# Pass A of a token mixer in another order: forget, query, gate, value, with outputs gated ahead of their root

### What is the reference?

```python
f = lb + (1.0 - lb) * jax.nn.sigmoid(fa)
o_a, s_a_new = gated_recurrence(silu(qa), 1.0 - f, ia, log(f), s_a)   # ia: values
o_a = o_a * rsqrt(mean(square(o_a), -1) + NORM_EPS) * a_norm_g
o_a = o_a * silu(ga)
...
# gated_recurrence, for each chunk of tokens
b = cumsum(logf)
q_dec, k_dec, k_to_end = q * exp(b), k * exp(-b), k * exp(b_last - b)
intra = where(causal, q_dec @ k_dec.T, 0) @ v
inter = q_dec @ s
s = exp(b_last) * s + k_to_end.T @ v
o = intra + inter
```

### What does the change do?

The products of pass A come in the order forget, query, gate, value, and the weights are loaded in that order. ScalarE evicts all gates in slots 8 to 11; logarithms, scans, exponentials and keys stand beside the value slots 12 to 15, the last head's in slot 0 of the next block. Scores move to slots 2 to 5, states to 4 to 7, outputs to 8 to 11, means to 12 to 15 (11 to 14 in block 4). A new step `gate` multiplies an output bank by gain and gate into the gate's own tile once the square is made; the norm then only multiplies that by the root. Gates have two sets of tiles and squares and roots four buffers each in pass A, the new ones in the half of hT that pass B fills later. The eight sample units of pass A, before in slots 5, 8, 11, 14 of blocks 1 and 2, are spread over blocks 1 to 3. The core of the diff (`it` is the block, `u` the slot, `j = it - 1` the block of tokens being mixed):

```diff
-GROUPS = {"A": "fqvg", "B": "vkqg"}
+GROUPS = {"A": "fqgv", "B": "vkqg"}
...
+SAMPLE_AT = {"A": ((1, 8), (1, 10), (2, 0), (2, 6), (2, 8), (2, 10), (3, 0), (3, 7)),
+             "B": tuple((it, u) for it in (5, 6) for u in (5, 8, 11, 14))}
...
     j = it - 1
     if j >= 0:
-        if u < 4:
-            out += [("kv", j, u), ("sc", j, u)]
-        if it in (1, 5) and u == 3:
+        if (it, u) in ((1, 6), (5, 3)):
             out.append(("ssc", pass_of(it)))
-        if it in (1, 5) and u == 4:
+        if (it, u) in ((1, 7), (5, 4)):
             out.append(("sintra", pass_of(it)))
-        if it == 7 and u == 4:
-            out.append(("smu", "B"))
-        if it in (3, 7) and u == 6:
-            out.append(("sms", pass_of(it)))
         if pass_of(j) == "A":
-            at = {5: ("o", j, 0), 6: ("o", j, 1), 7: ("ms", j, 0), 8: ("ms", j, 1), 10: ("o", j, 2), 11: ("o", j, 3),
-                  12: ("ms", j, 2), 13: ("ms", j, 3)}
-            out += [at[u]] if u in at else []
+
+            if 4 <= u < 8:
+                out.append(("kv", j, u - 4))
+            if 2 <= u < 6:
+                out.append(("sc", j, u - 2))
+            if 8 <= u < 12:
+                out.append(("o", j, u - 8))
+            if (it, u) == (3, 11):
+                out.append(("sms", "A"))
+            first = 12 if it < 4 else 11
+            if first <= u < first + 4:
+                out.append(("ms", j, u - first))
         else:
+            if u < 4:
+                out += [("kv", j, u), ("sc", j, u)]
+            if it == 7 and u == 4:
+                out.append(("smu", "B"))
+            if it == 7 and u == 6:
+                out.append(("sms", "B"))
             at = {5: [("o", j, 0)], 6: [("o", j, 1), ("ctr", j, 0)], 7: [("ctr", j, 1), ("ms", j, 0)], 8: [("ms", j, 1)],
                   10: [("o", j, 2)], 11: [("o", j, 3), ("ctr", j, 2)], 12: [("ctr", j, 3), ("ms", j, 2)], 13: [("ms", j, 3)]}
             out += at[u] if u in at else []
-        if it in (1, 2, 5, 6):
-            for q in range(4):
-                i = 4 * (it in (2, 6)) + q
-                if u == (5, 8, 11, 14)[q]:
-                    out += [("inter", pass_of(it), i), ("skv", pass_of(it), i, 0)]
-                if u == (5, 8, 11, 14)[q] + 1:
-                    out.append(("skv", pass_of(it), i, 1))
+        p = pass_of(it)
+        for i, at in enumerate(SAMPLE_AT[p]):
+            if (it, u) == at:
+                out += [("inter", p, i), ("skv", p, i, 0)]
+            if (it, u) == (at[0], at[1] + 1):
+                out.append(("skv", p, i, 1))
...
+        hB = hT[:].rearrange("p a b -> p (a b)")[:, 4 * NTOK:8 * NTOK]
+        SGS = [SG, hB[:, 0:4096].bitcast(F32).rearrange("p (h t) -> p h t", h=4)]
+        ob += [hB[:, 4096 + i * 1024:5120 + i * 1024].bitcast(F32) for i in range(2)]
+        rs += [hB[:, 6144 + i * 1024:7168 + i * 1024].bitcast(F32) for i in range(2)]
...
+        def depth(w):
+
+            return 4 if (w[1] if w[0] == "sms" else pass_of(w[1])) == "A" else 2
+
+        def sg_of(j):
+            return SGS[j % 2] if j < 4 else SG
...
-                        e.wait_ge(s["mix"], MSN["ms", j - 1, idx] + 1)
-                    dst = SG[:, idx, :]
+                    back = 2 if j <= 4 else 1
+                    if j >= back:
+                        e.wait_ge(s["mix"], MSN["ms", j - back, idx] + 1)
+                    dst = sg_of(j)[:, idx, :]
...
+                    if 1 <= it < 5 and u == 0:
+                        exps(j, 3)
+                        if j:
+                            root(("ms", j - 1, 3))
+                        if it == 1:
+                            ln_s()
+                    if 1 <= it < 5 and u == 1:
+                        turn_keys(j, 1)
+                        if it == 1:
+                            exps_s()
+                            turn_sample("A")
                     if it < 4:
-                        if u < 4:
-                            tanh_f(it, u)
-                        if 4 <= u < 8:
-                            silu_q(it, u - 4)
-                        if it == 0 and u == 3:
-                            tanh_f(0, "s")
-                        if it == 0 and u == 7:
-                            silu_q(0, "s")
-                    if it in (3, 7) and u == 5:
-                        square(("sms", pass_of(it)))
-                    if 0 <= j < 4:
-                        if u in (6, 7):
-                            square(("ms", j, u - 6))
-                        if u == 8:
-                            if it == 3:
-                                root(("sms", "A"))
-                            root(("ms", j, 0))
-                            root(("ms", j, 1))
-                        if u in (11, 12):
-                            square(("ms", j, u - 9))
-                        if u in (13, 14):
-                            root(("ms", j, u - 11))
+                        if u < 12:
+                            (tanh_f, silu_q, silu_g)[u // 4](it, u % 4)
+                        if it == 0 and u in (3, 7, 11):
+                            (tanh_f, silu_q, silu_g)[u // 4](0, "s")
+                    if (it, u) == (3, 10):
+                        square(("sms", "A"))
+                    if (it, u) == (7, 5):
+                        square(("sms", "B"))
+                    if 0 <= j < 4 and 8 <= u < 12:
+                        square(("ms", j, u - 8))
...
                     if it < 4:
-                        if u == 8:
+                        if u == 12:
                             ln_f(it, 0)
                             ln_f(it, 1)
-                        if u == 9:
+                            if it == 3:
+                                root(("sms", "A"))
+                        if u == 13:
                             exps(it, 0)
                             ln_f(it, 2)
-                        if u == 10:
+                        if u == 14:
                             exps(it, 1)
                             ln_f(it, 3)
-                        if u == 11:
+                        if u == 15:
                             exps(it, 2)
-                        if u == 12:
-                            exps(it, 3)
-                            if it == 0:
-                                ln_s()
-                        if u == 13:
                             turn_keys(it, 0)
-                            if it == 0:
-                                exps_s()
-                        if u == 15:
-                            turn_keys(it, 1)
-                            if it == 0:
-                                turn_sample("A")
-                    elif it < 8:
+                    if it < 4 and j >= 0 and u in (13, 14, 15):
+                        root(("ms", j, u - 13))
+                    if it == 4 and u in (12, 13):
+                        root(("ms", j, u - 12))
+                    if it == 4 and u == 14:
+                        root(("ms", 3, 2))
+                        root(("ms", 3, 3))
...
+            def gate(j, h):
+
+                e.wait_ge(s["sq"], MSN["ms", j, h] + 1)
+                e.wait_ge(s["ea"], EV[j, "g", h][1])
+                e.scalar_tensor_tensor(out=sg_of(j)[:, h, :], in0=o_bank(("o", j, h))[:], scalar=tc("ag")[:, h:h + 1], in1=sg_of(j)[:, h, :],
+                                       op0=ALU.mult, op1=ALU.mult).then_inc(s["nrm"], 1)
...
                 if j < 4:
-                    e.tensor_tensor(out=hT[:, h, t0:t0 + 512], in0=rs[n % 2][:], in1=SG[:, h, :], op=ALU.mult).then_inc(s["mix"], 1)
+                    e.wait_ge(s["nrm"], ON["o", j, h] + 1)
+                    e.tensor_tensor(out=hT[:, h, t0:t0 + 512], in0=sg_of(j)[:, h, :], in1=r[:], op=ALU.mult).then_inc(s["mix"], 1)
...
+                    if 1 <= it < 5 and u == 0:
+                        qk(j, 3)
+                        if j:
+                            norm(("ms", j - 1, 2))
+                    if 1 <= it < 5 and u == 1:
+                        if j:
+                            norm(("ms", j - 1, 3))
+                        if it == 1:
+                            scan_s()
+                            qk_s()
+                    if it < 4 and 12 <= u:
+                        v_evict(it, u - 12)
+                        if it == 0 and u == 15:
                             v_evict(0, "s")
...
+                    if 0 <= j < 4 and 9 <= u < 13:
+                        gate(j, u - 9)
+                    if (it, u) in ((3, 13), (7, 8)):
                         norm_s(pass_of(it))
-                    if 0 <= j < 4:
-                        if u in (8, 9):
-                            norm(("ms", j, u - 8))
-                        if u == 13:
-                            norm(("ms", j, 2))
-                        if u == 15:
-                            norm(("ms", j, 3))
+                    if 0 <= j < 4 and u in (14, 15):
+                        norm(("ms", j, u - 14))
+                    if it == 4 and u == 15:
```

(102 more changed lines are left out.)

1 line of the change is left out of this document (added).

### Where does the old version spend its time?

One profiled execution on the slowest core, in us unless ns is written; L12 is line 12 of the kernel. 1 busy time (PEld: TensorE's weight loads), 2 busy tenths in 40 slices (PEclk: granted clock), 3 DMA queues, 4 the chain that ended last, 5 costly groups with the idle time before them and its releaser, 6 DMA issues.

```text
span 1274.3 us, 17492 instructions; the slowest of 8 cores (1260.4 to 1274.3 us)
## 1 busy us (share of the span) xinstructions
PE 1012.7 (79%) x5186; PEld 486.9 (38%) x5186; DVE 712.2 (56%) x1260; ACT 341.5 (27%) x584; POOL 317.0 (25%) x267
## 2 busy tenths in 40 slices
PE   1848586768888985155799999999999998998874
PEld 0424242324434432022344544534454453433431
DVE  0256666567677764073687534444343444777864
ACT  0333334345565564011111111111111111222221
POOL 3342444200143100442222420123003000333332
PEclk9869697989999988586899999999999999999987
DMA  6662545412042200885454740054104000233322
GB/s 177 185 154 83 139 143 143 126 33 59 22 133 92 75 17 9 264 211 128 132 158 135 183 138 1 22 177 137 62 1 154 1 5 13 65 87 89 87 79 66
DMA packets 94587, 126.95 MB, mean 100 GB/s; under 512 B 57632, under 2 KB 63136, under 8 KB 94496
## 3 DMA queue, kind: packets, MB, share of 16 engines
q1 hardware_dynamic: 40608, 112.45, 28.2%
q10 hardware_dynamic: 53888, 13.38, 6.4%
HBM read 94.61 MB, written 17.83 MB: 88 GB/s over the span
## 4 chain that ended last, share of the span: by engine, by line
PE 37%; DVE 7%; DMA 7%; issue 3%; POOL 3%; ACT 2%; ACTq 1%; DVEq 0%; SPq 0%; POOLq 0%
PE psb L1361 11%; PE psb L1367 11%; PE psb L1381 10%; DMA hT<-hb 2%; PE psb L1400 2%; PE psb L1343 2%; DVE st L1521 2%; DVE R L1537 2%; POOL rs L1621 2%; DVE R L1559 2%; DMA stage<-w_out 2%; DMA h2T<-hb 1%; ACT hb L1451 1%; DMA xsl<-xp 1%; DMA stage<-wu 1%
## 5 line engine op out<-in xcount | busy, mean ns | idle before, releaser
L1361 PE MATMUL psb<-hT,wgs 128*128 128x512 bf16 (+2 forms) x880 | 184.8, 354 | 35.4 <-DMA hT<-hb 35.2
L1381 PE MATMUL psb<-wds,actb 128*128 128x512 bf16 x748 | 179.2, 379 | 6.4 <-DVE R L1559 6.2
L1367 PE MATMUL psb<-hT,wus 128*128 128x512 bf16 (+2 forms) x880 | 182.2, 351 | 0.0
L1548 DVE TENSOR_TENSOR actb<-sgt,psb 128x512 bf16<-128x512 f32 (+2 forms) x110 | 66.7, 606 | 206.0 <-PE psb L1367 194.6
L1467 ACT ACTIVATE sgt<-psb 128x512 f32<-128x512 f32 (+2 forms) x110 | 58.6, 533 | 393.7 <-PE psb L1361 384.9
L1559 DVE TENSOR_TENSOR R<-psb,R 128x512 f32<-128x512 f32 x204 | 137.0, 688 | 34.6 <-PE psb L1381 26.1
L477 PE MATMUL psb<-xTb,wA 128*128 128x512 bf16 x384 | 107.8, 437 | 58.5 <-POOL wA L224 32.4
L1361 PEld LDWEIGHTS psb<-hT,wgs 128*128 128x128 bf16 x880 | 86.5, 99 | 121.5 <-issue 42.7
L1367 PEld LDWEIGHTS psb<-hT,wus 128*128 128x128 bf16 x880 | 86.9, 99 | 78.5 <-issue 4.9
L1381 PEld LDWEIGHTS psb<-wds,actb 128*128 128x128 bf16 x748 | 71.9, 98 | 92.7 <-issue 14.5
L1400 PE MATMUL psb<-w,h2T 128*128 128x512 bf16 x272 | 74.8, 424 | 38.1 <-DMA h2T<-hb 38.1
(11 more groups left out here) (154 smaller groups left out, 1301.4 us busy)
## 6 DMA issues: line engine op xcount, KB each, us to landing
stage<-wl SPq DMA_DIRECT2D x32, 512.0 KB, 4.5
stage<-wd SPq DMA_DIRECT2D x22, 512.0 KB, 4.7
stage<-wg SPq DMA_DIRECT2D x20, 512.0 KB, 4.6
stage<-wu SPq DMA_DIRECT2D x20, 512.0 KB, 5.4
stage<-xT SPq DMA_DIRECT2D x16, 512.0 KB, 6.2
xsl<-xp SPq DMA_DIRECT2D x16, 512.0 KB, 4.1
yp<-R SPq DMA_DIRECT2D x16, 512.0 KB, 2.9
wB<-sa SPq DMA_DIRECT2D x8, 512.0 KB, 5.3
```

Source lines behind the costliest of these rows:

```text
L1361: r = e.matmul(ps[B_G][:, 0:n], lhsT=wgs[G % 2][:, k, hs(c)], rhs=hT[:, k, t0:t0 + n], start=(k == 0), stop=(k == 7))
L1367: r = e.matmul(ps[bank][:, 0:n], lhsT=wus[G % 2][:, k, hs(c)], rhs=hT[:, k, t0:t0 + n], start=(k == 0), stop=(k == 7))
L1381: r = e.matmul(ps[B_D[q]][:], lhsT=actb[(G * NB + b) % 2][:, c, hs(t - BTILES[b][0])], rhs=wds[G % 2][:, c, half(q)], start=(c == 0), stop ...
L1548: e.tensor_tensor(out=actb[(G * NB + b) % 2][:, c, 0:n], in0=sgt[m % 2][:, 0:n], in1=ps[u_bank(G, m)][:, 0:n], op=ALU.mult).then_inc(s["ac ...
```

### What were the times without the change?

| | us |
|---|---|
| median of 3 runs (lowest, highest) | 1276.77 (1275.37, 1279.85) |
| the profiled execution's own time | 1275.8 |
| its span on the profiled (slowest) core | 1274.3 |
| TensorE matmuls busy | 1012.7 (79% of the span) |
| VectorE busy | 712.2 (56%) |
| ScalarE busy | 341.5 (27%) |
| GpSimd busy | 317.0 (25%) |

### What was predicted before the run?

VectorE's work, about 43 us per block, was the floor; new blocks were put at 50 us against 61.6. Three blocks save 35 us, block 0's stop some 11, less 4: net -42 us, 1235 us, range 1218 to 1260.

### Faster or slower?

About level: a run takes 0.43% more time than it did.

The changed kernel takes 1282.53 us (median of 20 runs) against 1277.56 us for the kernel before on the same chips: ratio 1.0043, 95% interval 1.0026 to 1.006. The forecast was 1235 us, so some 47 us that it counted on are missing. The profiled execution took 1281.58 us, its span on the slowest core is 1280.0 us.

What follows compares the result with a forecast made beforehand.

Steps and rivals of the forecast that it cites:

- the value stage: Last four slots of each new block: about 20 us, bounded by VectorE's scans, keys, values and norms.
- the first twelve slots: Slots 0 to 11 of each new block: twelve slots at about 2.5 us, 30 us.
- The stop at the end of block 0: TensorE's 16.93 us stop shrinks by some 11 us; block 1's inputs and the sample's own chain still hold it.
- The 4 us taken off: Allowance for sample units two slots apart waiting for states, and pass A's leftovers in pass B's first block: 4 us.
- The forecast way to a slower time: Value stage keeps the 26 us chain, sample waits eat the rest: blocks 65 us, about 1287 us; slower 0.09.

### Why was the prediction wrong?

The forecast was 1235 us, faster by 42 us; measured were 1282.53 against 1277.56 us, slower by 5. Two terms of its sum failed, by 47.8 us together. The first is the value stage, a block's last four slots, in which TensorE makes the value products: moving the means (matmuls that average an output's squares) beside these products closed a ring of waits through the queues of three engines and one PSUM bank, so that the value stages of blocks 1 to 3 took 80.8 us where 60 had been forecast. The runs show this cause, and that opening the ring gives some 17 us. The second is the first twelve slots of the same blocks, 117.0 us where 90 had been forecast: 90 us is about what TensorE's matmuls alone take there, so the forecast left no room for waits. Some 6 us of this is shown to come from sample units (the work on the sample sequences' states) that wait for their states; the rest is read from the trace alone. A longer first block of pass B came on top.

**The stop at the end of block 0.** Forecast to shrink by 11 us, with block 1's inputs still holding it; block 1 began 14.0 us earlier, and where TensorE had stopped for 16.93 us it now waited 6.35 us for the cast of block 1's inputs. This term was right in its reason and near in size.

**The value stage, "about 20 us, bounded by VectorE".** This step failed. It summed VectorE's work and did not follow the program order of the other queues. The means share one bank, so each waits for the logarithm with which ScalarE begins the root of the mean before. On ScalarE that root stands behind the logarithm of the forget gate of a later head. That logarithm needs a buffer that is free when VectorE has made the keys of an earlier head. VectorE makes those keys after evicting the next value product, and TensorE makes that product after the mean. One round took 9.8 us per head, in which VectorE waited 4.5 to 4.9 us for the product, ScalarE 6.0 us for the keys and TensorE 4.4 to 4.8 us for the root. The stages took 25.7, 24.6 and 30.5 us. Two different edits that open this ring show it. With each mean one slot later, behind the next value product, the stages took 17.7, 16.1 and 20.0 us and the kernel 1264.91 us, ratio to the kernel before 0.9908 (0.9876 to 0.9941). With one mean in four in another bank, and the order untouched, they took 21.3, 20.6 and 26.5 us and the kernel 1268.67 us, ratio 0.9958 (0.9934 to 0.9983). In block 2 the chain from the first logarithm to the last keys took 26.1 us in the changed kernel and 20.4 with the means later (184.19 to 204.57 us), 6 us of it beside the next block's forget products (from 198.35 on). So the 20 us of the forecast were the right size for the stage once the ring was open, though with the means later part of its work stood beside the next block's forget products, which grew by about 4 us in blocks 2 and 3.

The Trainium skill, "Perfetto Trace Analysis", section Optimizing Tensor Performance, asks that independent matmul groups rotate through different PSUM banks, so that the evacuation of one overlaps the matmuls of the next; the run with the second bank agrees, at 12.4 us over three stages. The Trainium skill, "PSUM — Partial Sum Buffer", section Engine vs sequencer instructions, says that ScalarE's and VectorE's queues are strictly first in, first out and that matmuls run in program order; the trace agrees, since in each round three engines sat idle at the head of their queues with ready work of other heads behind it.

**The stop's price at half clock.** The ring costs TensorE twice: after each wait a mean's matmul pair took 2.05 us in place of 1.02, and a value product up to 3.51 us in place of 1.89. In block 2's value stage the granted clock was 0.72 of full speed, between the levels of 1.2 and 2.4 GHz; with the means later it was 0.89 there.

**Twelve slots at 2.5 us, 30 us.** This step failed too, and it cost the sum more than the ring did. It was stated without a row, and about right for block 3 alone (31.9 us); block 1 took 38.3 us and block 2 46.8 us. On the slowest core TensorE's matmuls by themselves were busy for 30.8, 30.8 and 27.3 us of these slots, at granted clocks of 0.90, 0.89 and 1.00, and its waits took 7.0, 16.0 and 4.2 us. The longest wait of block 1, 3.2 us, was for the masked scores of VectorE. Block 2 holds four sample units, three of them two slots apart, and TensorE waited 5.4 us for GpSimd's cast of a state and 4.0 us, in two waits, for the values that GpSimd masks for one sequence. With the units spread 2, 3 and 3 over the blocks, these slots took 36.5 us in block 2 and 36.5 in block 3, and the kernel 1274.9 us, ratio 0.9992 (0.997 to 1.0014), about 6 us below the changed kernel. The 4 us taken off for sample waits and for pass B's first block together were too few.

**Pass B's first block.** It took 60.5 us against 53.4. Its key stage took 19.3 against 10.5 us and its gate stage 18.3 against 12.5, while values and queries got shorter. What either place costs the kernel was not settled: with scores and states earlier the key stage fell to 12.9 us but the value stage rose by 4.0 (kernel 1281.54 us, ratio 1.0037, as the changed one); with means and roots two slots earlier the gate stage fell to 11.4 us but the query stage rose by 4.6 (kernel 1277.83 us, ratio 1.0002, 0.9977 to 1.0027, which just overlaps the changed kernel's interval, so that a gain of some 5 us is likely but its size is not shown).

**The sum.** From the forecast of -42 us: +20.8 for the value stages, +27.0 for the first twelve slots (117.0 against 90), +3.1 for pass B's first block (7.1 against the 4 us taken off), -3.0 for block 0: +5.9 us, and +5.0 were measured. Some 17 us were taken back by opening the ring and 6 by spreading the sample units.

**The forecast way to a slower time** (a value stage that keeps the whole 26 us chain of logarithm, scan, exponentials and keys, sample waits that eat the rest, blocks of 65 us, 1287 us) is close to what happened: blocks 1 to 3 took 64.0, 71.4 and 62.4 us. Of its two reasons the sample waits were seen; the chain was not the limit, the ring was. It had been given a chance of 9%.

With later means, wider sample units and block 4's earlier scores and states together the kernel took 1252.58 us, ratio 0.9833 (0.9782 to 0.9884). Its first twelve slots still took 38.4, 41.1 and 39.1 us, 28.6 us over the forecast, and on its slowest core TensorE's matmuls were busy for 30.3, 31.3 and 30.5 us of them. So what lies between this time and 1235 us stands mainly in waits in these slots, on VectorE's masked scores and sample states among others; no run took them away.

### What carries over to other kernels?

When work is moved between slots, walk the wait that each instruction meets at the head of its queue, round all engines, until it leads back to where it began: a ring costs the sum of its parts per turn, however idle each engine looks. A single buffer (here one bank for all means) between two engines that also wait for each other elsewhere is where such rings close; placing the consumer's input one slot behind the work that must not wait, or giving it a second buffer, opens it. A floor from an engine's work, VectorE's or TensorE's, is a floor and not a forecast: here one stage was priced at VectorE's work, the price of the other came out at TensorE's, and the waits came on top.

### What did the runs show of the hardware?

A change of ScalarE's function table cost 1.28 us and nothing beside it: in block 2 of the changed kernel the load ran from 187.26 to 188.54 us, and the next activation began at 188.55. All 1,160 loads in the traces of the eight kernels, over all cores, took the same 1.28 us, and the next activation began within 0.02 us of each.

VectorE's operations with two SBUF inputs could take longer beside a busy GpSimd: in the kernel before a pair of scans took 3.96 us while GpSimd was busy for all of that time, in the changed kernel a pair took 2.33 us at the same place of the chain. Over the eight cores of the kernel before, all 52 scans of the mixer that ran beside an idle GpSimd took 1.19 to 1.23 us; of the 76 that overlapped its work 44 took more than 1.3 us, up to 2.06, and the others did not. What decides it was not isolated. The Trainium skill, "SBUF — State Buffer", section Who interferes with whom, says that such a VectorE instruction contends with a GpSimd instruction that reads SBUF; the slow scans agree with it, the others show that not every overlap costs VectorE time, and no run here took GpSimd's work away.
